# Squaring the keys on GpSimd instead of ScalarE in a hybrid decoder layer

## What was changed

The step `sqk` moves from the ScalarE lane to the GpSimd lane, with an assumed duration of 2.4 us instead of 1.06 us, and gets a semaphore of its own. ScalarE did it as an activation with the function Square; GpSimd does it as a multiplication of the keys with themselves. The buffers are the same, and so are the waits of the step: the SiLU of the keys, and the sums of the unit before.

```diff
@@ -226,7 +226,7 @@
                 after += [("out", (u - 3) * 2 + 1, "ss")]
             yield st("act", ("conv", u, "silu", j), 1.06, *after, table="silu")
             if j == 1:
-                yield st("act", ("conv", u, "sqk"), 1.06, ("conv", u, "silu", 1), *([("conv", u - 1, "sq")] if u else []))
+                yield st("pool", ("conv", u, "sqk"), 2.4, ("conv", u, "silu", 1), *([("conv", u - 1, "sq")] if u else []))
             elif j == 0:
                 yield st("act", ("conv", u, "sqq"), 1.06, ("conv", u, "silu", 0))
 
@@ -880,7 +880,7 @@
-        a_c = [count("a_c0", "silu sqq"), count("a_c1", "silu sqk"), count("a_c2", "silu")]
+        a_c = [count("a_c0", "silu sqq"), count("a_c1", "silu"), count("a_c2", "silu")]; g_sq = count("g_sqk", "sqk")
@@ -1075,6 +1075,11 @@
+                        elif name == "sqk":
+                            if u:
+                                g_.wait_ge(p_q.sem, p_q.at(u - 1, "sq"))
+                            g_.wait_ge(a_c[1].sem, a_c[1].at(u, "silu"))
+                            g_sq.up(g_.tensor_tensor(out=sqk, in0=ring[u % 3]["k"], in1=ring[u % 3]["k"], op=ALU.mult), u, "sqk")
                         elif name == "t0":
@@ -1275,7 +1280,7 @@
-                        pe.wait_ge(a_c[1].sem, a_c[1].at(u, "sqk"))
+                        pe.wait_ge(g_sq.sem, g_sq.at(u, "sqk"))
@@ -1516,11 +1521,6 @@
-                        elif name == "sqk":
-                            if u:
-                                act.wait_ge(p_q.sem, p_q.at(u - 1, "sq"))
-                            act.wait_ge(a_c[1].sem, a_c[1].at(u, "silu"))
-                            a_c[1].up(act.activation(out=sqk, in_=R["k"], func=AF.Square), u, "sqk")
```

## The program it belongs to

```python
def l2norm(x):
    xf = x.astype(jnp.float32)
    return xf * lax.rsqrt(jnp.sum(xf * xf, axis=-1, keepdims=True) + EPS)
...
    proj = h @ w_in
...
    qkv_c, new_buf_b = causal_dwconv(qkv, buf_b, conv_b_w)
    qkv_c = jax.nn.silu(qkv_c)
    q, k, v = jnp.split(qkv_c, [D_K, 2 * D_K], axis=-1)
    q = l2norm(q.reshape(bsz, L, N_HEADS, HEAD_K))
    k = l2norm(k.reshape(bsz, L, N_HEADS, HEAD_K))
...
    o, S = gated_delta_chunked(q, k, v, beta, g, s0)
    o = rmsnorm(o, onorm_w) * jax.nn.silu(zB.reshape(bsz, L, N_HEADS, HEAD_V).astype(jnp.float32))
    yB = o.reshape(bsz, L, D_V).astype(x.dtype) @ w_out_b
```

## The kernel as it stood

| | before |
|---|---|
| median of 3 runs | 1521.07 us (1517.43 to 1633.46) |
| the profiled execution, slowest core | 1519.37 us |
| its span, first to last instruction | 1517.7 us |
| spans of the 8 cores | 1498.0 to 1517.7 us |
| TensorE matmul busy | 1148.8 us (76%) |
| VectorE busy | 811.2 us (53%) |
| ScalarE busy | 816.7 us (54%) |
| of that, 163 table loads | 209.1 us |
| GpSimd busy | 461.3 us (30%) |

### One profiled run, no edit

How to read it: one execution, slowest core, us unless ns; L and a number is a source line. 1 busy time by engine, 2 the same in 40 slices (tenths; PEclk the granted TensorE clock), 3 DMA queues, 4 the chain that set the end, 5 groups by cost and what they waited for, 6 DMA issues and landing times. The chain is left out here.

```text
span 1517.7 us, 29192 instructions; the slowest of 8 cores (1498.0 to 1517.7 us)
## 1 busy us (share of the span) xinstructions
PE 1148.8 (76%) x8890; PEld 635.9 (42%) x9032; DVE 811.2 (53%) x1483; ACT 816.7 (54%) x1672; POOL 461.3 (30%) x722
## 2 busy tenths in 40 slices
PE   1322235888878788789899798988887199999997
PEld 1122212444444444445555554554555045444443
DVE  0133352767766767676766867757855011333335
ACT  1034421877876787866667776675755021433342
POOL 1000002343432343363455263455435111111110
PEclk9955556999999899899999999898987599999999
DMA  7622106021021021021232223031228961122113
GB/s 143 116 88 79 57 2 108 21 45 26 15 48 26 12 52 26 15 48 26 73 74 54 71 48 81 12 78 33 61 67 134 197 149 57 60 86 93 56 56 139
DMA packets 59941, 99.81 MB, mean 66 GB/s; under 512 B 13816, under 2 KB 39960, under 8 KB 56208
## 3 DMA queue, kind: packets, MB, share of 16 engines
q0 software_dynamic: 10352, 33.97, 13.8%
q1 hardware_dynamic: 49440, 63.98, 13.5%
HBM read 105.24 MB, written 27.11 MB: 87 GB/s over the span
## 5 line engine op out<-in xcount | busy, mean ns | idle before, releaser
L1333 PE MATMUL ps_B<-sb_hT,sb_arena 128*128 128x512 bf16 x960 | 264.3, 399 | 26.2 <-ACT sb_arena L1501 5.8
L1271 PE MATMUL ps_B<-sb_hT,sb_wt 128*128 128x512 bf16 x989 | 262.8, 392 | 25.0 <-DMA sb_wt<-w_head 13.7
L63 ACT ACT_TABLE_LOAD x163 | 209.1, 1283 | 50.2 <-PE ps_B L1834 28.2
L1627 DVE SCALAR_TENSOR_TENSOR sb_arena<-sb_arena,sb_vecs 128x1024 f32<-128x1024 f32 x144 | 204.1, 1418 | 35.1 <-POOL sb_arena L1088 31.9
L1834 PE MATMUL ps_B<-sb_hT,sb_arena 128*128 128x512 bf16 (+1 forms) x627 | 126.5, 341 | 29.2 <-PEq L989 26.1
L1577 ACT ACTIVATE sb_arena<-ps_B 128x256 bf16<-128x256 f32 x224 | 87.2, 395 | 111.5 <-PE ps_B L1380 110.8
L1271 PEld LDWEIGHTS ps_B<-sb_hT,sb_wt 128*128 128x128 bf16 x1024 | 91.4, 99 | 111.7 <-issue 38.4
L1333 PEld LDWEIGHTS ps_B<-sb_hT,sb_arena 128*128 128x128 bf16 x1024 | 90.5, 101 | 104.3 <-issue 38.9
L1889 DVE TENSOR_TENSOR sb_arena<-ps_B,sb_arena 128x512 f32<-128x512 f32 (+1 forms) x66 | 44.8, 678 | 156.9 <-PE ps_B L1834 156.9
L1685 DVE CAST_PREDICATED sb_arena<-sb_mkb,ps_B 128x256 bf16<-128x256 uint16 x160 | 69.0, 431 | 88.4 <-PE ps_B L1390 87.8
L1866 ACT ACTIVATE sb_arena<-ps_B 128x512 bf16<-128x512 f32 (+1 forms) x66 | 38.8, 587 | 127.9 <-PE ps_B L1834 127.8
(11 more groups left out here) (268 smaller groups left out, 2363.2 us busy)
## 6 DMA issues: line engine op xcount, KB each, us to landing
sb_arena<-xp SPq DMA_DIRECT2D x32, 512.0 KB, 3.9
sb_wt<-w_head POOLq DMA_DIRECT2D x8, 1024.0 KB, 8.9
sb_arena<-w_bra POOLq DMA_DIRECT2D x32, 256.0 KB, 4.7
S_s<-sb_arena SPq DMA_DIRECT2D x8, 1024.0 KB, 5.4
y_p<-sb_arena SPq DMA_DIRECT2D x16, 512.0 KB, 2.9
sb_wt<-ada_w POOLq DMA_DIRECT2D x6, 1024.0 KB, 12.2
za_scratch<-sb_arena SPq DMA_DIRECT2D x32, 128.0 KB, 2.2
xbs_scratch<-sb_arena SPq DMA_DIRECT2D x32, 128.0 KB, 2.0
```

The costliest lines, as they stand in the source:

```text
L63: self.act.preload_act_table_set(self.SETS[name])
L1271: ins = pe.matmul(out=B[0][:, :], lhsT=wt[:, k, j * 128:(j + 1) * 128], rhs=hT[:, k, t0:t0 + 512], start=(k == 0), stop=(k == 7))
L1333: ins = pe.matmul(out=B[1][:, :], lhsT=wA[:, j, k, :], rhs=hT[:, k, t0:t0 + 512], start=(k == 0), stop=(k == 7))
L1627: d_c[j].up(dve.scalar_tensor_tensor(out=acc, in0=pres[j][:, t:t + HW], scalar=vecs[:, V_CB + t * 24 + ch:V_CB + t * 24 + ch + 1], in1=acc ...
```

## Measured

New time over old: 1.0143, so slower.

The kernel with the squares on GpSimd is slower: 1540.84 us, median of 4 runs (1539.7 to 1542.72), against 1517.43 and 1521.07 us before. The ratio is 1.0143, 95% interval 1.0116 to 1.017, which is some 22 us.

A forecast was written before the change was run, and what follows sets the result against it. No engine was taken as full: TensorE was closest to a limit, the rest waits between engines in a fixed order. 1521 - 6 + 3 + 1.5 = 1519.5, say 1519 us, between 1504 and 1535 us 8 times in 10.

The forecast's parts named there:

- GpSimd's own later work: GpSimd queue, taps behind the squares: most of the 40 us was to fit into gaps; no delay in the sum.
- the size of the disturbance: VectorE beside GpSimd's squares: 0.5 us lost for each square, 8 us in all, a third showing: 3 us slower.
- The gain from ScalarE: 16 squares taken off ScalarE, 17.0 us: a third comes back, mostly in the first stretch, 6 us less.
- Later factors: Factors of each unit come some 1.5 us later; three ring buffers cover all but the last unit: 1.5 us slower.
- The planned order: Order of all engines, planned anew: may move the time by some microseconds either way.
- GpSimd's time: 16 added multiplications on GpSimd: 2.5 us each, 40 us of GpSimd.
- The strongest way to end slower: Every square holds back a first tap VectorE awaits, and convolutions feeding the preps: 2.5 us per unit, 40 us, 1561 us.

## Afterwards

### Why the prediction was wrong

The prediction was 1519 us, no change, with a range up to 1535 us. The kernel took 1540.84 us, 1.43% more, which lies outside the range.

**The main cause.** While GpSimd squares the keys, VectorE can't do the operations that work from SBUF to SBUF (the convolution taps and the casts of the scan state): one that begins during the square ends only behind it. 13 of the 16 squares held one, for some 18 us in all. With the square moved alone, in the unchanged order, the kernel took 1542.79 us against 1517.87 us. With a square on GpSimd that nobody reads, and ScalarE's square kept, it took 1538.56 against 1517.1 us, and VectorE was busy 18.8 us longer. With 13 tiny copies in place of each of those squares, which occupied GpSimd even longer (42.1 against 31.0 us more than before) but left VectorE nearly as it was (2.5 us more), it took 1527.35 us. By this comparison at least 11.2 of the 21.5 us belong to VectorE being held, and up to 10.2 us to GpSimd's own later work.

**How it reached the end time.** TensorE waited longer for VectorE's results, and it spent more of the stage at the lower of its two clock levels (1.2 and 2.4 GHz). In the mean of the 8 cores TensorE was idle 13.3 us longer in the heads stage and took 8.4 us more for the same matmuls, with 15.2 us more at 1.2 GHz. The time at the lower level rose only in the runs with whole squares on GpSimd. So the clock is probably part of the price of the waits; the prediction has no term for it.

**The step that failed: the size of the disturbance and how much of it shows.** The prediction took 0.5 us of VectorE for each square, 8 us in all, of which a third would show: 3 us. In the same order of instructions VectorE was busy 840.9 us with the squares on GpSimd and 820.9 us with them on ScalarE. That is 20.0 us, or 1.25 us for each square. How much of it showed is known from the squares that nobody reads and the copies: 16.3 us of VectorE (830.0 against 813.7 us) went with 11.2 us of time, so some two thirds showed and not one. The estimate was formed as a mean friction, although the moment it rested on already held the rule. Undisturbed, two taps take 2.56 us and the product 1.09 us (medians of before); together they took 3.31 and 2.02 us, because each waited for what was left of the other. A square of 1.89 us, or 2.31 in the mean, has more left than such a product. That VectorE was only some 70% busy in this stage (96 of 130 and 86 of 120 us in two stretches before) did not help, since its operations lie on chains that TensorE, ScalarE and it pass back and forth, such as the scan, where a cast of 0.23 us took 1.63 us and the next matmul waited for it.

**A term put at nothing: GpSimd's own later work.** The prediction let the 40 us of GpSimd fit into its gaps and gave their delay no place in the sum. The run with the tiny copies prices such an occupation at up to 10.2 us.

**The gain from ScalarE: predicted 6 us, measured none.** With the squares left out altogether, the unchanged order took 1519.02 us against 1517.87 us, ratio 0.9999 (0.9975 to 1.0022). That ScalarE was 82% busy in the first stretch was no sign that its time was worth anything.

**Later factors: predicted 1.5 us, not seen.** The square that nobody reads costs as much (ratio 1.0137, 1.0119 to 1.0156) as the one that the factors wait for (1.0143).

**The planned order: predicted some microseconds either way, right.** The new order with ScalarE's squares kept cost 0.24% (0.01 to 0.47%), and without any square it was no slower than before (ratio 0.9984, 0.996 to 1.0009), in spite of 8 more table loads.

**GpSimd's time: predicted 40 us, measured 36.9 us**, at 1.89 us for an undisturbed square and 2.31 us in the mean. This term was right within a tenth.

**The strongest way to end slower** was that squares hold back the first taps for which VectorE waits, 40 us. VectorE's wait for first taps was 31.9 us before and 32.9 us after, so that is not where the time went. Its direction was right, but it was no more than half of the cost: the run with tiny copies, where that wait rose to 39.2 us, bounds it at about 10 us.

**What stays open.** The 11.2 and 10.2 us are a bound and not a clean split, and each is uncertain by some 3 us (the intervals of the two ratios, 1.0119 to 1.0156 and 1.0044 to 1.0086). The tiny copies load GpSimd's queue by more than a square does, and no run held VectorE without occupying GpSimd. Nor does a run take TensorE's waits and its clock apart.

### What to carry to other kernels

Before work goes to an idle GpSimd, ask what VectorE will do at that moment: if it mostly works from SBUF to SBUF, each long GpSimd operation is time taken from VectorE too, and GpSimd's low busy share says nothing about it. A busy engine is not a bottleneck for being busy; a run with the work left out (here the squares, at 0.9999 of the time before) tells cheaply whether moving it can gain anything. In a kernel whose order is planned on the host, issue the same plan on the other engine, and the new plan on the old engine, before either is blamed.

### What the runs showed of the hardware

- The holding goes both ways and is complete. A cast of 0.23 us that met the square took 1.63 us; the square, when the tap came 0.07 us earlier, took 2.95 instead of 1.89 us.
- Operations of VectorE with an operand in PSUM were never held: 128x512 products stayed between 675 and 693 ns, while the 128x1024 taps from SBUF ranged from 1265 to 3801 ns.
- Many tiny GpSimd operations leave VectorE nearly alone (taps 1423 against 1418 ns in the mean), but pay for it themselves: a copy of 128x3 took 183 ns in the median and up to 1320 ns.
- With squares on GpSimd TensorE was at 1.2 GHz for 173.1 us of the heads stage, and for 178.2 us with the squares that nobody reads; in the five kernels without such squares it was 154.5 to 163.0 us (means of 8 cores). Before, it was idle 158.6 us of the stage, after 171.9 us.
- GpSimd needed 1.89 us for the 128x1024 bf16 square for which ScalarE needs 1.06 us. The Trainium skill, page "GPSIMD Engine Reference", section "Engine selection", calls GpSimd about twice as slow as VectorE for operations with two inputs; no run here has this square on VectorE, so that is neither shown nor denied.
